# Another order of work in the first tiles and at the seam between two stages, and a last output in two pieces

## The edit

On TensorE, the scores of position 0 (`Psc(0)`) go ahead of the gate projections `Pga`, and the projections by the last block, `Pgb(0)` and `Pgb(1)`, go behind `so(0)`, `Pva(2)`, `su(0, 1)`, `Pvb(2)`, `Psc(1)`, `so(1)` and `Pu(0)`; `Pgb(2)` and `Pga(2)` go ahead of `T1(3)`. VectorE and ScalarE follow that order, and the load of the first sample states is issued one block of weights earlier. At the seam, two blocks of up weights are asked for ahead of another one, the down weights are loaded in six parts instead of five, with parts (6 to 9) and (15 to 19) issued at c = 9, and some pieces of tiles 14 to 16 change their place. At the end, the second half of the last tile's down projection is done in two pieces of 256 columns, its sum of squares in three parts, and its norm and store in two.

```diff
-    WFO = (0, 6, 9, 13, 19)
+    WFO = (0, 6, 9, 13, 15, 19)
...
+            e.wait_ge(l_win[VB], 16)
+            load_sin(0)
             e.wait_ge(l_win[GA], 16)
-            load_sin(0)
+            load_sin(1)
             load_x(3)
-            load_sin(1)
...
                 for n in DOWN[s]:
+                    if r == NT - 1:
+                        for hf, ready in enumerate((d_yl, d_y)):
+                            e.wait_ge(ready, 1 if hf == 0 else NT)
+                            e.dma_start(out=y_d[n * 128:(n + 1) * 128, hf * 512:hf * 512 + 512],
+                                        in_=X[XS2[r % 3]][:, hf * 512:hf * 512 + 512]).then_inc(o_y[r % 3], 16)
+                        break
...
                 if i == 16:
                     e.wait_ge(t_f, 17)
                     load_wfi(FA)
+                    e.wait_ge(t_rk, 17)
+                    load_wfi(RQ)
+                    load_wfi(RK)
...
-                Ssc(k)
                 if i == 16:
                     e.wait_ge(t_q, 17)
                     load_wfi(QA)
-                    load_wfi(RQ)
-                    load_wfi(RK)
+                Ssc(k)
...
-                elif c == 5:
+                elif c == 6:
                     mvp(16)
+                elif c == 9:
+
+                    e.wait_ge(d_og, 17)
+                    e.wait_ge(a_on, 17)
+                    load_wfo(1, 6, 9)
+                    load_wfo(4, 15, 19)
...
                     e.dma_start(out=Wfi[:, 16:20].rearrange("p c k a f -> p c (k a f)"), in_=w_fi_d[:, 18:22],
                                 max_dma_last_dim=8192).then_inc(l_wfi[9], 16)
-                    e.wait_ge(d_og, 17)
-                    load_wfo(1, 6, 9)
-                    load_wfo(3, 13, 19)
+                    load_wfo(3, 13, 15)
                 elif c == 13:
                     rs2(16)
-                elif c == 16:
+                elif c == 17:
                     e.wait_ge(t_xn2, 17)
                     e.wait_ge(o_h2, 16 * 12)
-                    load_wfo(4, 19, 22)
+                    load_wfo(5, 19, 22)
...
             def yrs(r):
                 e.wait_ge(a_ysq, r + 1)
+                if r == NT - 1:
+                    e.wait_ge(a_ysq, r + 2)
+                    k = own.mark(e.tensor_tensor(out=st[:, 12:13], in0=st[:, 12:13], in1=st[:, 13:14], op=ALU.add))
+                    e.wait_ge(own_p, k)
+                    e.wait_ge(a_ysq, r + 3)
+                    k = own.mark(e.tensor_tensor(out=st[:, 8:9], in0=st[:, 12:13], in1=st[:, 14:15], op=ALU.add))
+                    e.wait_ge(own_p, k)
...
             PkT(0)
             Pqk(1)
+            Psc(0)
             Pga(0)
             Pga(1)
             PkT(1)
             q32T()
-            Pgb(0)
-            Pgb(1)
-            Psc(0)
+            so(0)
             Pva(2)
-            so(0)
             su(0, 1)
             Pvb(2)
-            for i in range(2, 17):
+            Psc(1)
+            so(1)
+            Pu(0)
+            Pgb(0)
+            su(1, 2)
+            Pgb(1)
+            Po(0)
+            PkT(2)
+            Pgb(2)
+            Pga(2)
+            T1(3)
+            Pqk(2)
+            for i in range(3, 17):
...
                 if c == 0:
                     Psc(16)
-                    Pog(14)
...
-                elif c == 7:
-                    Pog(15)
...
-                elif c == 15:
+                elif c == 16:
                     T2(16)
...
                         ins.then_inc(t_up, 1)
+                        if s == 0 and part == 1:
+                            if c == 1:
+                                Pog(14)
+                            elif c == 7:
+                                Pog(15)
...
+                        if nd == 2 * NT - 1:
+                            for part in range(2):
+                                e.wait_ge(d_dn, nd - 2 + part)
+                                bk = dbank(ti, hf + part)
+                                for c in range(22):
+                                    ins = e.matmul(bank(bk)[:, 0:256], lhsT=actT[:, c, (n % 4) * 128:(n % 4 + 1) * 128],
+                                                   rhs=Wfo[:, c, 512 + 256 * part:768 + 256 * part], start=c == 0, stop=c == 21)
+                                ins.then_inc(t_dn, 1)
+                            break
...
             keys(1)
-            ropex(2)
-            q32()
-            keys(2)
             e.wait_ge(l_cbf, 16)
             e.wait_ge(l_tab, 16)
             mask(0)
             upre(0)
             vb(0)
+            ropex(2)
+            q32()
             upre(1)
             uadd(0)
+            keys(2)
...
+                if r == NT - 1:
+                    e.scalar_tensor_tensor(out=xs[:, 0:512], in0=xs[:, 0:512], scalar=st[:, 10 + r % 2:11 + r % 2], in1=wnf[:, 0:512],
+                                           op0=ALU.mult, op1=ALU.mult).then_inc(d_yl, 1)
+                    e.scalar_tensor_tensor(out=xs[:, 512:1024], in0=xs[:, 512:1024], scalar=st[:, 10 + r % 2:11 + r % 2],
+                                           in1=wnf[:, 512:1024], op0=ALU.mult, op1=ALU.mult).then_inc(d_y, 1)
+                    return
...
```

More of the change, by code:

```diff
@@ L342, in build_program @@
         l_wfi = [sem("l_wfi%d" % i) for i in range(10)]
-        l_wfo = [sem("l_wfo%d" % i) for i in range(5)]
+        l_wfo = [sem("l_wfo%d" % i) for i in range(6)]
         l_sin, o_sin = [sem("l_sin%d" % i) for i in range(2)], [sem("o_sin%d" % i) for i in range(2)]
@@ L379, in build_program @@
         l_cws = sem("l_cws")
+        d_yl = sem("d_yl")
         t_dn, d_dn, a_ysq, p_yrs, d_y = sem("t_dn"), sem("d_dn"), sem("a_ysq"), sem("p_yrs"), sem("d_y")
@@ L525, in sync @@
             for i in range(3):
-                e.wait_ge(o_y[i], 16 * ((NT - i + 2) // 3))
+                e.wait_ge(o_y[i], 16 * ((NT - i + 2) // 3 + (i == (NT - 1) % 3)))
             e.wait_ge(o_nc, 16)
@@ L923, in q32T @@
                 e.wait_ge(d_rope, 2)
-                e.wait_ge(a_vb, 2)
+                e.wait_ge(d_scm, 1)
                 for h in range(4):
@@ L934, in Psc @@
                 e.wait_ge(a_qk, i + 1)
-                e.wait_ge(d_q32, 1)
-                if i >= 1:
+                if i == 0:
+                    e.wait_ge(a_vb, 2)
+                else:
+                    e.wait_ge(d_q32, 1)
                     e.wait_ge(d_scm, i)
@@ L1036, in su @@
                 if i == 1:
-                    e.wait_ge(d_scm, 1)
+                    e.wait_ge(d_q32, 1)
                 else:
@@ L1067, in tensor @@
             q32T()
-            Pgb(0)
-            Pgb(1)
-            Psc(0)
+            so(0)
             Pva(2)
-            so(0)
             su(0, 1)
             Pvb(2)
-            for i in range(2, 17):
+            Psc(1)
[11 more added lines that the diff above has]
+            for i in range(3, 17):
                 k, k1 = i - 2, i - 3
-                if i > 2:
-                    Pf(i)
+                Pf(i)
                 Psc(i - 1)
@@ L1081, in tensor @@
                     so(u)
[L1082 to L1087, removed]
+                Prq(i)
+                Pog(k1)
+                Prk(i)
+                Py(k1, 0)
+                Py(k1, 1)
                 Pu(k)
-                if i > 2:
-                    Pq(i)
+                Pq(i)
                 for u in units(i):
@@ L1093, in tensor @@
                 Po(k)
-                if i > 2:
-                    Pva(i)
+                Pva(i)
                 if i + 1 < NT:
                     T1(i + 1)
[L1098 to L1101, removed]
+                Pvb(i)
+                T2(k1)
                 PkT(i)
@@ L1386, in scalar @@
             ktx(1)
+            sox(0)
             gbx(0)
             gbx(1)
-            sox(0)
             for i in range(2, 17):
@@ L1416, in tail @@
             def tail(c):
-                if c == 0:
-                    ogTx(14)
-                elif c == 2:
+                if c == 2:
                     osq(15)
@@ L1427, in tail @@
                     onx(15, 1)
+                elif c == 5:
                     osq(16)
                 elif c == 7:
-                    ogTx(15)
                     onx(16, 0)
@@ L1488, in scalar @@
                             silu(f - 1)
+                        elif f == 2:
+                            ogTx(14)
+                        elif f == 14:
+                            ogTx(15)
                     q = sample_ft(s, c)
@@ L1514, in scalar @@
                 for n in DOWN[s]:
+                    if r == NT - 1:
+                        e.wait_ge(p_yrs, r)
+                        for j, (b0, b1) in enumerate(((0, 512), (512, 768), (768, 1024))):
+                            e.wait_ge(d_dn, 2 * r + 1 + j)
+                            e.activation(out=xj[:, b0:b1], in_=X[XS2[r % 3]][:, b0:b1], func=AF.Square, accum_out=st[:, 12 + j:13 + j]
+                                         ).then_inc(a_ysq, 1)
```

(9 more changed lines are left out.)

## The program it belongs to

```python
def _trunk(x, pos, s_a, s_b, s_c, ...):
    for l in range(DEPTH):
        h = _rmsnorm(x, w_norm1[l]).astype(x.dtype)
        mix, sa, sb = _token_mix(h, pos, s_a[l], s_b[l], w_in[l], lb_all[l], hgrn_norm_w[l],
                                 ret_norm_w[l], w_out[l])
        x = x + mix
        h = _rmsnorm(x, w_norm2[l]).astype(x.dtype)
        ff, sc = _conv_ffn(h, s_c[l], w_ffn_in[l], conv_w[l], conv_b[l], w_ffn_out[l])
        x = x + ff
    y = _rmsnorm(x, w_norm_f).astype(x.dtype)

def _conv_ffn(h, buf, w_up, conv_w, conv_b, w_down):
    up = h @ w_up
    ext = jnp.concatenate([buf.astype(up.dtype), up], axis=1)
    c = conv_b + sum(ext[:, j:j + nt] * conv_w[j] for j in range(CONV_W))
    u, g = jnp.split(c, 2, axis=-1)
    return (jax.nn.silu(g) * u) @ w_down, ext[:, nt:]
```

## Baseline

| what | before |
| --- | --- |
| time, median of 3 (lowest, highest) | 973.71 us (972.34, 973.9) |
| the profiled execution: its time, its span on the slowest core | 970.66 us, 969.1 us |
| TensorE busy | 892.8 us (92%) |
| VectorE, ScalarE, GpSimd busy | 643.6, 526.8, 403.9 us |
| TensorE waiting in 0 to 110 us: for the first normalized tiles; for blocks of `w_in` | 11.9 us; 7.3 and 4.4 us |
| store of a tile of y (512 KB), issue to landing, median | 2.6 us |

### Profiler output for the unedited kernel

The page is one execution under the profiler, slowest core; times in us unless marked ns, Lnnn a source line. Parts: engine busy times, 40 slices in busy tenths (PEclk is TensorE's granted clock), DMA queues, the critical chain, the costliest instruction groups (busy, mean ns, idle before and its releaser), DMA issues.

```text
span 969.1 us, 20195 instructions; the slowest of 8 cores (963.6 to 969.1 us)
## 1 busy us (share of the span) xinstructions
PE 892.8 (92%) x6000; PEld 478.2 (49%) x6000; DVE 643.6 (66%) x989; ACT 526.8 (54%) x1198; POOL 403.9 (42%) x668
## 2 busy tenths in 40 slices
PE   3978999999999999989889899999999999999996
PEld 2635555556565666644344344444444444444443
DVE  1764777777777777767767138886288872788822
ACT  3434777777777777666565025664065641566510
POOL 4216555555555655575333014444044440344400
PEclk9998999999999999999899899999999999999998
DMA  9995225233223232489949422001220011300012
GB/s 172 171 193 147 95 94 135 92 112 108 101 101 116 103 103 102 121 153 186 192 111 188 104 109 71 7 7 44 87 93 7 6 51 66 114 7 4 6 44 109
DMA packets 33177, 92.89 MB, mean 96 GB/s; under 512 B 3632, under 2 KB 10032, under 8 KB 33072
## 3 DMA queue, kind: packets, MB, share of 16 engines
q1 hardware_dynamic: 25776, 63.81, 19.3%
q0 software_dynamic: 7296, 27.79, 17.9%
HBM read 88.72 MB, written 30.65 MB: 123 GB/s over the span
## 4 chain that ended last, share of the span: by engine, by line
PE 43%; DVE 15%; ACT 14%; issue 12%; DMA 10%; POOL 4%; ACTq 1%; DVEq 0%; POOLq 0%; SPq 0%
PE ps L1148 16%; PE ps L838 10%; PE ps L1173 8%; DVE cc L1813 5%; DVE cc L1816 4%; DMA RA_win<-w_in 4%; PE ps L1006 4%; ACT cc L1481 3%; DMA Wfo<-w_fo 3%; ACT og L1337 2%; DMA Sin<-ss 2%; DMA X<-x 2%; ACT og L1335 2%; ACT ccS L1507 1%; DVE Pc L1552 1%
## 5 line engine op out<-in xcount | busy, mean ns | idle before, releaser
L1173 PE MATMUL ps<-h2T,RA_wfi 128*128 128x512 bf16 x1280 | 290.1, 382 | 13.9 <-DVE cc L1816 11.7
L1173 PEld LDWEIGHTS ps<-h2T,RA_wfi 128*128 128x128 bf16 x1280 | 122.4, 98 | 161.7 <-issue 26.6
L838 PE MATMUL ps<-RA_win,hT 128*128 128x512 bf16 x816 | 192.4, 384 | 7.3 <-DMA RA_win<-w_in 7.3
L1148 PE MATMUL ps<-Wfo,actT 128*128 128x512 bf16 x704 | 155.5, 383 | 4.2 <-DMA Wfo<-w_fo 4.2
L1813 DVE SCALAR_TENSOR_TENSOR cc<-ps,convw,cc 128x511 f32<-128x511 f32 x176 | 131.1, 745 | 34.1 <-ACT carry L1486 31.9
L1481 ACT ACTIVATE cc<-ps,convw 128x512 f32<-128x512 f32 x176 | 133.7, 782 | 25.0 <-PE ps L1173 23.5
L1816 DVE SCALAR_TENSOR_TENSOR cc<-ps,convw,cc 128x510 f32<-128x510 f32 x176 | 131.8, 749 | 18.7 <-DVE cc L1813 0.5
L787 POOL TENSOR_TENSOR actT<-cc,sgl 128x512 bf16<-128x512 f32 x88 | 103.3, 1174 | 72.7 <-DVE cc L1816 62.2
L1452 ACT ACTIVATE sgl<-cc 128x512 bf16<-128x512 f32 x88 | 55.6, 632 | 124.1 <-POOL cc L768 104.5
L838 PEld LDWEIGHTS ps<-RA_win,hT 128*128 128x128 bf16 x816 | 77.3, 99 | 89.6 <-issue 13.5
L1148 PEld LDWEIGHTS ps<-Wfo,actT 128*128 128x128 bf16 x704 | 69.5, 99 | 88.9 <-issue 8.1
(11 more groups left out here) (174 smaller groups left out, 1399.2 us busy)
## 6 DMA issues: line engine op xcount, KB each, us to landing
X<-x SPq DMA_DIRECT2D x18, 512.0 KB, 3.9
x1s<-X SPq DMA_DIRECT2D x17, 512.0 KB, 2.6
X<-x1s SPq DMA_DIRECT2D x17, 512.0 KB, 3.3
y<-X SPq DMA_DIRECT2D x17, 512.0 KB, 2.6
RA_win<-w_in POOLq DMA_DIRECT2D x8, 1024.0 KB, 34.1
Sin<-ss SPq DMA_DIRECT2D x16, 512.0 KB, 3.9
nss<-Sin SPq DMA_DIRECT2D x16, 512.0 KB, 2.7
RA_wfi<-w_fi POOLq DMA_DIRECT2D x8, 1024.0 KB, 19.7
```

Of the source, the lines that this page charges most:

```text
L838: ins = e.matmul(bank(bk), lhsT=hT[i % 3][:, k, :], rhs=Win[:, m, k, :], start=k == 0, stop=k == 7)
L1148: return e.matmul(bank(dbank(ti, hf)), lhsT=lhs, rhs=Wfo[:, c, hf * 512:(hf + 1) * 512], start=c == 0, stop=c == 21)
L1173: ins = e.matmul(bank(f % 4), lhsT=w, rhs=h2T[:, :, k, :], start=k == 0, stop=k == 7)
```

## Measured

The edit saved 0.72% of the run time.

The changed kernel takes 965.99 us (median of 4 runs, 965.58 to 967.6) against 973.54 us: the ratio is 0.9928, with a 95% interval of 0.991 to 0.9945, so 5.4 to 8.8 us less. The profiled execution of the kernel before (970.66 us) was 2 to 3 us shorter than the medians of its other executions (972.91 to 973.54 us), so the traces are compared stage by stage and not by their spans.

The account below looks back on a forecast made before the run. TensorE, busy for 92% of the span, was taken as the bound, so only its idle stretches could be won back. Head 4.5, seam 4.0 and end 0.7 us sum to 9.2 of 973.7 us, giving 964.5 us (959.5 to 970.5).

Parts of the forecast that it names:

- The seam, 4.0 us forecast: Between the stages: of 8.6 us of TensorE waits (down weights 4.2, normalized tile 2.3, up weights 2.1), 4.0 us gained.
- The feared way to a slower kernel: Seam and head: early down weights delay last four up-weight chunks, reordered work waits for VectorE; together 978 us.
- The head, 4.5 us forecast: First tiles: 3.82 us weight wait and slow set (1.7 us) mostly go, some returns as VectorE waits; 4.5 us gained.
- The end, 0.7 us forecast: Behind the last matmul: add and square shrink about 0.9 us, extra GpSimd add costs 0.4, store halves; 0.7 us gained.

## Afterwards

### Why the prediction was right, and where not

The forecast was 964.5 us (959.5 to 970.5 us), and the kernel took 965.99 us. Direction and size held. The main cause is at the seam between the two stages: the pieces of tiles 14 to 16 at other places and two blocks of up weights asked for sooner, with everything else as before, took 968.8 us against 972.91 us (0.9961, interval 0.9948 to 0.9974), more than half of the whole gain. The rest is the head (971.53 us with its new order alone, 0.9985) and the end (0.7 us in the trace; it was not run alone).

- **The seam, 4.0 us forecast: right in size, in part by luck.** The forecast named three moves: seven chunks of down weights asked for sooner, two blocks of up weights asked for sooner, and the last transpose one step later. It did not name the new places of the transposes and copies of tiles 14 and 15, and these alone took 970.32 us against 973.09 us. The early down weights, named first, took away the 4.2 us wait for them; alone they took 971.07 us (0.9989, interval 0.9973 to 1.0006), or 1.9 us less than the kernel before in the mean without the one execution of 978.91 us, and on top of the other pieces they add nothing that shows: the seam ends 2.7 us sooner with those pieces alone, and as much with the down weights too.
- **What decides at the seam.** Two transfers of one queue do, the last four chunks of up weights and the last part of the down weights. Before the change the slowest core's chain ran through the second, which landed 29.17 us after its request; after it, through the first. In the mean of the cores TensorE waited 2.3 us for the up weights and 2.8 us for the down weights before, and 7.7 us for the up weights alone after, whose transfer takes 22.3 us instead of 20.4 us beside the early down weights. What pays is that the up weights are asked for 2.6 us sooner, because TensorE is held up less ahead of that request: on core 1 two sets of 16 matmuls ahead of it took 5.30 us instead of 3.62 us, each behind a wait of 2.2 us, and with the change one does (5.09 us, behind 2.71 us). That this request is the link is read from the stage times of seven kernels; it was not moved by itself, although its place is free 7.4 us before GpSimd asks.
- **The feared way to a slower kernel** (early down weights hold back the last up weights) did come about, by the 1.9 us longer transfer, but on top of the other pieces it only ate what the vanished wait for down weights had given.
- **The head, 4.5 us forecast: too large.** The step that failed was that the 3.82 us wait for the second gate's weights and the slow set of 5.30 us behind it (3.61 us at full clock) would mostly be gained, with only some of it back as waits for VectorE. The wait went, but on core 1 four things came: 3.15 us before the second sample output, for VectorE by way of a copy on ScalarE; 4.92 us before position 2's gates, for ScalarE; a slow set of 5.34 us behind that; and a slow set of 5.30 us for the first gate, whose wait, counted as unchanged at 1.69 us, became 2.24 us. Alone the head gave 1.5 us (0.6 to 2.4 us), and on top of seam and end some 2 us. With the copies that caused the 4.92 us put first, the wait fell to 0.68 us and the time stayed at 966.31 us, as GpSimd's keys then came 3.25 us late: behind the weights stands a chain through VectorE, ScalarE and GpSimd nearly as long.
- **The end, 0.7 us forecast: right**, 6.9 us instead of 7.6 us behind the last matmul (core 0). The smaller add and square saved 0.27 and 0.64 us, the sum of the pieces took 0.50 us, and the last store, half as large, landed in 2.0 us instead of 2.6 us.

### What to carry to other kernels

Where two transfers share a queue and both are waited for within one stage, issuing one sooner can move the wait to the other; look for what makes the request of the last one early. Here that was work of TensorE ahead of it, and an instruction of GpSimd that stands before the request although the place is already free. Before counting a wait as gained, ask which chain would be waited for next: here taking away one wait of 3.82 us uncovered others of 3.15 and 4.92 us. And where a wait starts differently on every core, as in this head (90.0 to 98.5 us in one execution), size it by repeated runs and not by one trace.

### What the runs showed of the hardware

- A wait of TensorE can cost more than itself: after 5.5 us of idling the granted clock's mean was 0.87 over the next 15.9 us, and 64 matmuls took 16.05 us, 2.1 us more than at 1.00. The Trainium skill, page "TensorE: Matmul & The Clock Gate", part 1, says that the array runs at 1.2 GHz when it has been idle and at 2.4 GHz when busy; the trace agrees in kind, with sets of 16 matmuls at 3.61 us, and at 5.30 to 5.34 us right behind some waits. The length of the one wait did not settle it here: in the head of the kernel after, a set behind 2.37 us took 3.61 us, and the next one behind 2.24 us took 5.30 us.
- The same 2 MB of up weights took 20.4 us in the kernel before, and 22.3 us with 1.75 MB of down weights asked for some 17 us earlier in the same queue. Their last 1 MB was still on its way: where it landed within 1.5 us of the new request (three cores) the up weights took 20.1 to 21.4 us, and where it took 2.5 to 3.9 us more (five cores) 22.8 to 23.7 us.
